# Expert 0's rows picked by a matmul with a one-hot matrix, and expert weights no longer loaded behind the gathers

## The edit

Expert 0's rows are no longer gathered. VectorE makes, for the three token tiles, a matrix that is 1 where a token's rank in expert 0 equals the slot (`hot_more`), and TensorE multiplies the token tiles by it, which gives the turned rows directly in bank 0: 8 blocks of the width times 3 tiles, 24 matmuls, placed after the first slot product and before the second. GpSimd's first gather is that of expert 1. The sync queue no longer waits for the gathers before the weights; only the last part of expert 2's weights, which overwrites `x_tok`, now waits until these matmuls are done. The remaining lines count the semaphores anew.

```diff
--- before.py
+++ after.py
@@ -307,7 +307,7 @@
         r_logit, r_aff, r_product, r_onehot, idx_ready, cnt_set = (
             sem(n) for n in ("r_logit", "r_aff", "r_product", "r_onehot", "idx_ready", "cnt_set"))
         RANK, COUNT, SLOT, REST = 1, 2, 3, 4
-        MASK, HOT, HOT_REST = 1, 2, 3
+        MASK, HOT, HOT_FIRST, HOT_REST = 1, 2, 3, 4
         x_alpha = sem("x_alpha")
         hot_set, hot_turned, hot_copied, put_done, added = (
             sem(n) for n in ("hot_set", "hot_turned", "hot_copied", "put_done", "added"))
@@ -421,6 +421,7 @@
                 sp.dma_start(third_w2b, w2_all[:, 3:4]).then_inc(w2_ready[2], 16)
                 sp.wait_ge(x_stored, 48 * (l + 1))
                 sp.wait_ge(x_alpha, 3 * (l + 1))
+                sp.wait_ge(xe_turned, E * l + 1)
                 sp.dma_start(third_w2a, w2_all[:, 0:3]).then_inc(w2_ready[2], 16)
 
             def load_over(l, e, s, old):
@@ -448,8 +449,6 @@
             sp.wait_ge(mix_done, 3)
             sp.wait_ge(trash_set, 16 * DEPTH)
             sp.wait_ge(u_stored, 32)
-            sp.wait_ge(xg_ready[0], 16)
-            sp.wait_ge(xg_ready[1], 16)
             load_13(0, 1, 1)
             load_2(0, 1, 1)
             load_third(0)
@@ -528,7 +527,7 @@
             def gather(e, s, g):
 
                 nc.gpsimd.tensor_copy(idx_col[s][:], idx[:, bass.ds(e, 1)]).then_inc(idx_set, 1)
-                pool.wait_ge(idx_set, g + 1)
+                pool.wait_ge(idx_set, g - l)
                 step(1)
                 nc.gpsimd.indirect_dma_start(xg[s], None, x_rows[l],
                                              bass.IndirectOffsetOnAxis(ap=idx_col[s][:], axis=0))\
@@ -549,7 +548,6 @@
                 with pool.Else():
                     pass
 
-            gather(0, 0, g0)
             gather(1, 1, g0 + 1)
             pool.wait_ge(cnt_set, l + 1)
             further(0)
@@ -896,7 +894,7 @@
             logits(1)
             logits(2)
 
-            pe.wait_ge(r_onehot, 3 * l + MASK)
+            pe.wait_ge(r_onehot, 4 * l + MASK)
             rank = B[6][:, 0:3 * E]
             nc.tensor.matmul(rank, before[:], mask.rearrange("p i e -> p (i e)"), start=True, stop=False)
             nc.tensor.matmul(rank[:, E:3 * E], ones[:], mask[:, 0:2].rearrange("p i e -> p (i e)"), start=False,
@@ -905,7 +903,7 @@
             for n, (t0, m) in enumerate(TILES):
                 last = nc.tensor.matmul(B[5][:, 0:E], ones[0:m, :], mask[0:m, n], start=(n == 0), stop=(n == 2))
             last.then_inc(r_product, 1)
-            pe.wait_ge(r_onehot, 3 * l + HOT)
+            pe.wait_ge(r_onehot, 4 * l + HOT)
 
             def to_slots(dst, left, right_of):
                 for n in range(6):
@@ -1037,15 +1035,21 @@
                     turn_hot(pair + p0)
                 further(e, s, w)
 
-            pe.wait_ge(r_onehot, 3 * l + HOT_REST)
+            pe.wait_ge(r_onehot, 4 * l + HOT_FIRST)
+            for k in range(KD):
+                for i, (t0, m) in enumerate(TILES):
+                    last = nc.tensor.matmul(B[0][:, k * C:(k + 1) * C], x_tok[0:m, i, k * P:(k + 1) * P],
+                                            hot_more[0:m, i], start=(i == 0), stop=(i == 2))
+            last.then_inc(xe_turned, 1)
+            pe.wait_ge(r_onehot, 4 * l + HOT_REST)
             to_slots(B[3][0:C, 0:E * (CHUNKS - 1)], hot_rest,
                      lambda n, m: right_rest[0:m, n].rearrange("p q e -> p (q e)")).then_inc(r_product, 1)
-            turn(g0, 0, n + 16)
+            v = 16 * 7 * l
             expert(0, 0, 0, 2 * n1 + 32, n1 + 16, n + 16, 0)
-            expert(1, 1, 1, 2 * n0 + 32, n0 + 16, n + 32, 0)
+            expert(1, 1, 1, 2 * n0 + 32, n0 + 16, v + 16, 0)
             expert(2, 0, 2, 48 * (l + 1), 32 * (l + 1), n + 32, 1)
             with pe.Fori(0, (E - 4) // 2) as it:
-                expert(it * 2 + 3, 1, 0, it * 32 + (2 * n1 + 64), it * 16 + (n1 + 32), it * 16 + (n + 48), it + 1)
+                expert(it * 2 + 3, 1, 0, it * 32 + (2 * n1 + 64), it * 16 + (n1 + 32), it * 16 + (v + 32), it + 1)
                 expert(it * 2 + 4, 0, 1, it * 32 + (2 * n0 + 64), it * 16 + (n0 + 32), it * 16 + (n + 48), it + 2)
             expert(E - 1, 1, 0, 2 * n1 + 256, n1 + 128, None, E // 2 - 1)
             put_rows(p0 + E // 2 - 1)
@@ -1270,7 +1274,11 @@
             V.tensor_tensor(right, oh6, value6.unsqueeze(2).to_broadcast([P, 6, E]), ALU.mult)\
                 .then_inc(r_onehot, 1)
 
-            mark(V.scalar_tensor_tensor(rank1, rank, 1.0, mask, ALU.add, ALU.mult))
+            after(V.scalar_tensor_tensor(rank1, rank, 1.0, mask, ALU.add, ALU.mult))
+            for i in range(3):
+                last = V.tensor_scalar(hot_more[:, i], route[:, R_IOTA + 1:R_IOTA + 1 + C], rank1[:, i, 0:1], None,
+                                       ALU.is_equal)
+            last.then_inc(r_onehot, 1)
             after(V.tensor_scalar(chunk6, rank6, float(C), None, ALU.is_ge))
             after(V.tensor_tensor(gates, mask, aff, ALU.mult))
             dve.wait_ge(r_product, 4 * l + SLOT)
@@ -1447,8 +1455,6 @@
             sp.wait_ge(uv_done, NH)
             load_13(1, 1, 1)
             load_2(1, 1, 1)
-            sp.wait_ge(xg_ready[0], 144)
-            sp.wait_ge(xg_ready[1], 144)
             load_third(1)
             load_rest(1)
```

## The computation

```python
def moe(x, r_w, r_b, w1, w3, w2):          # 16 experts in 4 groups, D_EXPERT = 512
    t = x.reshape(-1, D_MODEL)
    aff = jax.nn.sigmoid((t @ r_w).astype(jnp.float32))
    sel = aff + r_b.astype(jnp.float32)
    group_score = lax.top_k(sel.reshape(-1, N_GROUPS, EXPERTS_PER_GROUP), TOP_K)[0].sum(-1)
    g_star = jnp.argmax(group_score, axis=-1)
    in_group = (jnp.arange(N_EXPERTS) // EXPERTS_PER_GROUP)[None, :] == g_star[:, None]
    _, idx = lax.top_k(jnp.where(in_group, sel, -jnp.inf), TOP_K)
    w_sel = jnp.take_along_axis(aff, idx, axis=-1)
    w_sel = w_sel / jnp.sum(w_sel, axis=-1, keepdims=True)
    gates = jnp.einsum('tk,tke->te', w_sel, jax.nn.one_hot(idx, N_EXPERTS, dtype=jnp.float32))
    out = jnp.zeros(t.shape, jnp.float32)
    for e in range(N_EXPERTS):
        h = jax.nn.silu(t @ w1[e]) * (t @ w3[e])
        out = out + gates[:, e:e + 1] * (h @ w2[e]).astype(jnp.float32)
    return out.astype(x.dtype).reshape(x.shape)
```

## Baseline

| | before |
|---|---|
| median of 3 runs | 1187.07 us (1183.66 to 1187.38) |
| profiled execution, own time | 1187.07 us |
| profiled execution, span | 1185.4 us |
| TensorE matmul busy | 987.3 us, 83% |
| VectorE busy | 409.8 us, 35% |
| ScalarE busy | 174.3 us, 15% |
| GpSimd busy | 104.2 us, 9% |
| mean granted TensorE clock | 0.903 |
| bytes moved | 267.19 MB, mean 225 GB/s |
| chain that ended last | PE 68%, DVE 11%, DMA 8%, SPq 5% |

### Its profile

The page is one execution under the profiler, slowest core; times in us unless marked ns, Lnnn a source line. Parts: engine busy times, 40 slices in busy tenths (PEclk is TensorE's granted clock), DMA queues, the critical chain, the costliest instruction groups (busy, mean ns, idle before and its releaser), DMA issues.

```text
span 1185.4 us, 14389 instructions
## 1 busy us (share of the span) xinstructions
PE 987.3 (83%) x4730; PEld 481.7 (41%) x4731; DVE 409.8 (35%) x896; ACT 174.3 (15%) x333; POOL 104.2 (9%) x196
## 2 busy tenths in 40 slices
PE   3989988779989999949989784579788899998993
PEld 3656535323323333326646543245443233333331
DVE  2545445322233323361134422121431432233236
ACT  1000123111001110111122322111211011111000
POOL 2050000101000000023000002200020000000000
PEclk7989988799989999979899897789869899999998
DMA  7584532799969999938030102309269369999981
GB/s 209 148 261 124 170 124 93 242 384 363 372 222 352 379 381 383 375 94 284 14 142 1 41 23 67 89 19 393 92 206 343 147 238 376 376 378 372 384 307 45
DMA packets 131606, 267.19 MB, mean 225 GB/s; under 512 B 7370, under 2 KB 39142, under 8 KB 131539
## 3 DMA queue, kind: packets, MB, share of 16 engines
q1 hardware_dynamic: 121184, 237.75, 56.6%
q10 hardware_dynamic: 4979, 16.15, 3.9%
q0 software_dynamic: 5392, 12.60, 3.9%
HBM read 260.04 MB, written 7.15 MB: 225 GB/s over the span
## 4 chain that ended last, share of the span: by engine, by line
PE 68%; DVE 11%; DMA 8%; SPq 5%; issue 4%; ACT 3%; ACTq 0%; POOL 0%; DVEq 0%
PE bank L944 11%; PE bank L936 10%; PE wide L936 8%; PE bank L976 4%; PE bank L874 4%; PE bank L762 3%; PE wide L874 2%; PE wide L762 2%; PE bank L1687 2%; DMA w<-in_e_w 2%; PE bank L778 2%; DMA w<-in_state_conv 2%; PE bank L1588 2%; DMA dbuf<-in_a_w_pw 2%; PE bank L979 1%
## 5 line engine op out<-in xcount | busy, mean ns | idle before, releaser
L944 PE MATMUL bank<-w,dbuf 128*64 128x512 f32 x512 | 133.7, 669 | 18.2 <-DVE dbuf L1344 18.2
L936 PE MATMUL bank<-w,dbuf 128*64 128x512 f32 x512 | 119.2, 619 | 7.2 <-DMA w<-in_e_w 3.2
L936 PE MATMUL wide<-w,dbuf 128*64 128x512 f32 x512 | 113.4, 595 | 0.9 <-DMA w<-in_e_w 0.9
L1349 DVE COPY dbuf<-bank 64x512 f32<-64x512 f32 x64 | 44.1, 689 | 136.6 <-PE bank L944 136.2
L976 PE MATMUL bank<-dbuf,ukT 128*128 128x512 f32 (+1 forms) x144 | 79.4, 655 | 12.7 <-DVE dbuf L1359 5.9
L944 PEld LDWEIGHTS bank<-w,dbuf 128*64 128x64 f32 x512 | 44.7, 151 | 83.4 <-issue 83.2
L936 PEld LDWEIGHTS bank<-w,dbuf 128*64 128x64 f32 x512 | 42.5, 143 | 79.8 <-issue 78.1
L1687 PE MATMUL bank<-ident,w 128*128 128x128 f32 (+1 forms) x192 | 33.6, 330 | 35.3 <-DMA w<-in_cache_ckv 27.2
L936 PEld LDWEIGHTS wide<-w,dbuf 128*64 128x64 f32 x512 | 35.4, 137 | 66.0 <-issue 63.9
L530 POOL COPY idx_col<-idx 64x1 int32 (+1 forms) x32 | 5.7, 178 | 598.2 <-PE bank L923 426.4
L517 POOL DMA_DIRECT2D w<-in_cache_kpe x64 | 34.3, 536 | 267.8 <-PE bank L1742 165.0
(11 more groups left out here) (338 smaller groups left out, 1267.4 us busy)
## 6 DMA issues: line engine op xcount, KB each, us to landing
w<-in_e_w SPq DMA_DIRECT2D x90, 2048.0 KB, 18.6
dbuf<-in_a_w_pw SPq DMA_DIRECT2D x16, 512.0 KB, 6.1
w<-in_cache_ckv SPq DMA_DIRECT2D x64, 128.0 KB, 2.2
w<-u_rows SPq DMA_DIRECT2D x32, 142.0 KB, 2.9
dbuf<-in_a_w_pw ACTq DMA_DIRECT2D x1, 4096.0 KB, 16.0
dbuf<-in_e_w SPq DMA_DIRECT2D x2, 2048.0 KB, 16.4
dbuf<-in_b_w_o SPq DMA_DIRECT2D x1, 4096.0 KB, 12.9
x_tok<-in_e_w SPq DMA_DIRECT2D x2, 1536.0 KB, 17.3
```

What stands on the lines that cost most here:

```text
L936: last = nc.tensor.matmul(bank[n * C:(n + 1) * C], x[:, k], w[n][k], start=(k == 0), stop=(k == KD - 1))
L944: last = nc.tensor.matmul(bank[n * C:(n + 1) * C], h[:, k], w[k][:, n * 512:(n + 1) * 512], start=(k == 0), stop=(k == 3))
L1349: last = V.tensor_copy(y_pair[s * C:(s + 1) * C, h * 512:(h + 1) * 512], B[4 + s][h * C:(h + 1) * C, :])
```

## Expected

Layer 0 was taken as bound by the routing chain, then late-starting weights. Layer 0 savings of -6.8 us, plus +0.6 and +0.5 for the two starts, gave about -5.7 us: 1181.3 us, range 1176.5 to 1186.0.

## Measured

Slower: a run takes 0.72% more time than it did.

| | before | after |
|---|---|---|
| median, 20 runs each on the same chips | 1181.66 us (1175.39 to 1187.38) | 1190.58 us (1184.20 to 1194.26) |
| ratio to before, 95% interval | | 1.0072 (1.0051 to 1.0091) |
| profiled execution, span | 1185.4 us | 1190.6 us |
| TensorE matmul busy | 987.3 us | 1006.8 us |
| mean granted TensorE clock | 0.903 | 0.908 |

The changed kernel is 0.7% slower, 8.9 us by the medians. The weights do start early, and the waits on them in layer 0 are gone. But the 24 matmuls take 13.3 us in each layer.

A forecast was written before the change was run, and what follows sets the result against it.

The forecast's parts named there:

- The matmuls cost 0.22 to 0.26 us each, 5.3 to 6.2 us in all: Layer 0, expert 0's input: 24 half-clock matmuls priced from a row of six in 1.55 us, totalling 5.3 to 6.2 us.
- Up projection 0 starts near 217.5 instead of 216.93: Layer 0: matmuls from 209.7 us, then the 2.1 us slot product, put expert 0's up projection near 217.5 us.
- a gather that is taken off the path: Layer 0, expert 0's gather: issued 210.7, turned from 214.72 us; its removal was to be paid back in matmuls.
- Loads 16 us earlier take off 5.3 us of waits and 1.5 us of slow clock in layer 0: Layer 0, weights of experts 1 and 2: loads begin near 200 us, saving 6.8 us if TensorE runs without a break.
- In layer 1 earlier loads bring nothing: Layer 1: expert 1's weights already there, expert 2 waits 0.69 us on ScalarE; the swap costs 0 to 1 us.
- A clock that rises earlier may return 0 to 1 us a layer: TensorE, being busier, may raise its clock earlier and return about the 0 to 1 us swap cost.
- The strongest way to the other side: Matmuls 0.35 us each, both layers start about 3 us later, expert 1's gather delays TensorE: 1191 us; slower given 0.05.

## Review

### Why the change made the kernel slower, and where the forecast of a gain went wrong

Up projection 0, 1, 2 is the up projection of expert 0, 1, 2. The slot products are two groups of small matmuls on line 913 (911 after the change) that turn ranks into index lists; the new matmuls stand between them, and starts are counted from the first.

**The main cause.** Expert 0's input comes from 24 float32 matmuls that TensorE works off as 48 records in 13.3 us at 1.2 GHz, in both layers, between the first slot product and up projection 0. What they replace held only 5.2 us of TensorE's path: 2.97 us of idle time before the second slot product, in which TensorE waited for VectorE, and 2.21 us for turning and copying the gathered rows. Up projection 0 started 9.0 us after the first slot product before, and 17.0 us after it with the change. With the matmuls alone, and the weights held back behind the gather of expert 1, the kernel took 1190.33 us against 1181.36 us, a ratio of 1.0078, which is the loss of the whole change (1.0072). With a third of the matmuls the ratio was 0.9926, with twice as many 1.0307.

**"The matmuls cost 0.22 to 0.26 us each, 5.3 to 6.2 us in all": this is the step that failed.** The price came from a row of six records in 1.55 us, and the six were taken for six matmuls. The loop on that line has three. In every row counted here a float32 matmul that is no transpose stands as two records: 3 as x6, the 16 of an up projection as x32, the 24 new ones as x48. So the price was for half a matmul; a whole one took 0.55 us (13.3 us / 24). The row itself would have given 48 x 0.26 = 12.4 us, close to the 13.3 us measured. The Trainium skill, in "FP8 and Floating Point Precision", section "TensorE Precision Notes", says that true float32 takes four passes through the array. The trace shows the work of a float32 matmul as two records (x48 for 24), and the passes themselves it does not show.

**"Up projection 0 starts near 217.5 instead of 216.93": missed, by the same factor.** It started at 223.49 us in a profile that reached the slot product 1.46 us earlier, 8.0 us later in the stage. In layer 1 the forecast was 0 to 1 us and the measured start was 8.0 us late. The forecast also spoke of a gather that is taken off the path, and of both gathers landing at 216.24 us. The trace before has the second gather landing then; the first had landed by 214.72 us, when its rows were turned, and TensorE did not wait for it. This did not spoil the sum, which counted from the end of the first slot product to up projection 0: with 13.3 us in the place of 5.3 to 6.2 it gives 8 us, as measured.

**"Loads 16 us earlier take off 5.3 us of waits and 1.5 us of slow clock in layer 0": the mechanism was right, and hung on the step that failed.** The first load is issued at 200.28 us instead of 216.33 us, both waits on weights (0.94 and 4.39 us) are gone, and up projection 2 runs 7.0 us instead of 8.7. But this gain and the later start of up projection 0 were summed as if they were independent. TensorE waited for weights only because it was ready for them early. Once up projection 0 comes 8 us later, even late weights are there in time: with the matmuls in place and the loads held back, the up projections of experts 0, 1 and 2 waited for no weights and the time stayed the same (1190.33 against 1190.58 us). The loads' gain exists only without the matmuls: alone they took the kernel to 1176.61 us against 1181.36 us, a ratio of 0.9964, although the gather of expert 0 among the weights then costs 2.77 us of waiting.

**Where layer 0 ends up.** 8.0 us of later start, less 5.3 us of waits and 0.7 us of a faster up projection 0, leaves about 2 us; 1.7 us is what the trace has at the start of up projection 2, and its faster run brings that to nothing. The profiled execution still ends the layer 3.0 us later. These arise further on: one more down projection runs 5.35 instead of 3.65 us, and up projection 4 is broken by a gap of 1.10 us for which the profile names nothing. With the matmuls in place and the loads held back, the layer ended only 0.4 us later than before in its profiled execution. So it is not shown that these 3 us belong to the change. What the traces place is 5.1 us in layer 1; where in the kernel the rest of the 8.9 us between the medians arises stays open. That it comes with the matmuls is shown by the times: 1.0078 with them alone, 0.9964 with the early loads alone.

**"In layer 1 earlier loads bring nothing": held in the changed kernel.** Up projection 2 waits 0.69 us on ScalarE in both kernels. Layer 1 keeps 5.1 us of its 8.0, because the clock rises at an earlier place of the work: up projection 0 takes 8.21 instead of 9.69 us and down projection 0 takes 3.65 instead of 5.16.

**"A clock that rises earlier may return 0 to 1 us a layer": the give-back was larger, and its reason is not shown.** It returned 0.7 us in layer 0 and 3.0 us in layer 1. But the clock did not rise in the matmuls. Stretches of the changed kernel, layer 0, then layer 1 (from and to, length, busy time and count of PE, PEld, DVE, ACT and POOL, granted clock, DMA share, GB/s):

```profile
208.20:221.50 13.30, 13.30 (x50) 11.41 (x49) 6.82 (x40) 0.00 (x0) 1.40 (x3) 0.50 1.04 381
...
225.00:228.00 3.00, 3.00 (x14) 0.94 (x12) 0.00 (x0) 0.00 (x0) 1.31 (x3) 0.77 1.05 387
...
864.10:877.40 13.30, 13.30 (x50) 11.41 (x49) 6.76 (x39) 0.00 (x0) 1.32 (x3) 0.50 0.09 23
...
881.00:884.00 3.00, 3.00 (x14) 0.94 (x12) 0.00 (x0) 0.00 (x0) 1.50 (x4) 0.88 0.82 320
```

TensorE is busy for the whole 13.3 us and the clock is 0.50 throughout; it rises in the up projection. So the matmuls are paid for at 1.2 GHz. Nor does the give-back grow with them: up projection 0 of layer 0 took 8.29 us behind a third of the matmuls, 8.50 behind all and 8.48 behind twice as many, against 9.22 before.

**The strongest way to the other side named the right culprit, too small.** It put the matmuls at 0.35 us each and the time at 1191 us, 3.9 us over the 1187.07 us of the three runs then known. It came to 0.55 us each and to 8.9 us over the median of 20 runs, 1181.66 us. That its 1191 us lies next to the measured 1190.58 us is luck: its cost was too small, and the median it started from was 5.4 us too high. Expert 1's gather among the weights never held TensorE up: up projection 0 covers it.

### What to carry to other kernels

Before pricing new matmuls from a row, divide its count by the matmuls in the loop on that line. Here the ratio was two records for one, and the price doubled.

Compute that replaces a transfer lies with its whole duration on the engine that does it, at the clock which that engine has there. Compare it with what the path really loses in exchange, not with the transfer's length: here 5.2 us, of which 2.97 us were a wait for VectorE and 2.21 us the turning and copying, and none was a wait for the transfer. And when two parts of a change act on parallel branches that meet at one point, their effects are not summed: the later branch decides, and the run of each part alone tells which one it is.

### What the runs showed of the hardware

A busy TensorE was not a fast one here: 96 records of float32 matmuls with 128-wide weights and 64 moving columns kept it busy without a gap for 26.6 us and the granted clock stayed at 0.50, while in the up projection behind them it was 0.91 within 240 to 244 us.

The price of a small record followed the width of its weights and not its moving columns. All of the following are float32 at a granted clock of 0.50, from one record's start to the next within tiles of 128 rows, by the start times in the trace of the changed kernel; a few first steps are longer, by up to 0.05 us. With 128-wide weights the step is 0.21 us, for 16 moving columns (line 904) and for 64 (line 1041) alike. With 64-wide weights it is 0.11 us, again for 16 and for 64 (line 911). The Trainium skill, in "TensorE: Matmul & The Clock Gate", section "LDWEIGHTS (loading the stationary operand)", says that a weight load costs by its columns and not by its rows. The trace agrees: the LDWEIGHTS records of these lines last 0.29 to 0.33 us with 128 columns, on 128 rows and on 64 alike, and 0.18 to 0.23 us with 64 columns.

A record took longer in the loop that goes between full and half-high tiles than in full tiles alone. With the 128-row tile alone a record took 0.23 us (16 in 3.67 us); in the whole loop, where each block goes through tiles of 128, 128 and 64 rows, it took 0.28 us (48 in 13.35 us). So the other 32 records took 9.7 us, 0.30 us each. By the start times in the trace most records of the 128-row tiles follow at 0.21 us, the step to a 64-row one is 0.35 us, the step between its two records 0.27 us and the step back another 0.35 us. That the change of height is the cause was not tried by itself.
